# Query transposes written in final column order with one eviction per bank, and key evictions over 128 partitions

**Trace summary.** The page is one execution under the profiler, slowest core; times in us unless marked ns, Lnnn a source line. Parts: engine busy times, 40 slices in busy tenths (PEclk is TensorE's granted clock), DMA queues, the critical chain, the costliest instruction groups (busy, mean ns, idle before and its releaser), DMA issues.

```text
span 247.6 us, 5101 instructions; the slowest of 8 cores (246.2 to 247.6 us)
## 1 busy us (share of the span) xinstructions
PE 234.1 (95%) x1825; PEld 208.5 (84%) x1827; DVE 195.5 (79%) x403; ACT 157.4 (64%) x486; POOL 113.5 (46%) x150
## 2 busy tenths in 40 slices
PE   8999999999999999999999899999499799999995
PEld 3699999997778899999998799998286597669985
DVE  0368988824858999899998999999989999988332
ACT  3477965565758337976479964888667676486110
POOL 0215875670000001265852188884079946679400
PEclk9999999999999999999999999999959999999999
DMA  6999813125000482153134730499920000600002
GB/s 161 291 317 349 265 47 128 49 124 169 4 0 12 158 263 79 58 156 127 44 133 169 215 124 10 109 214 216 366 83 4 0 1 3 254 4 1 3 0 85
DMA packets 16555, 29.70 MB, mean 120 GB/s; under 512 B 1169, under 2 KB 13329, under 8 KB 15506
## 3 DMA queue, kind: packets, MB, share of 16 engines
q1 hardware_dynamic: 16528, 29.38, 38.7%
q10 hardware_dynamic: 2, 0.00, 0.0%
HBM read 28.86 MB, written 0.52 MB: 119 GB/s over the span
## 4 chain that ended last, share of the span: by engine, by line
PE 59%; DVE 19%; ACT 13%; issue 6%; POOL 2%; DVEq 0%; POOLq 0%; ACTq 0%
PE ps L1323 20%; PE ps L1319 9%; DVE selmask L1084 6%; PE ps L1493 5%; PE ps L1505 4%; PE ps L1478 4%; PE ps L1443 3%; PE ps L1403 3%; DVE w_low L1033 3%; PE ps L1363 2%; PE ps L1282 2%; ACT w_high L802 2%; PE ps L1450 2%; ACT attention L992 2%; ACT junk L789 2%
## 5 line engine op out<-in xcount | busy, mean ns | idle before, releaser
L1323 PE MATMUL ps<-w_high,ht_parts 128*128 128x256 f32 (+1 forms) x384 | 50.2, 283 | 0.0
L1323 PEld LDWEIGHTS ps<-w_high,ht_parts 128*128 128x128 f32 x384 | 46.8, 191 | 0.2
L1084 DVE TENSOR_SCALAR_CACHE_REDUCE selmask<-score,topk_state 128x1024 bf16<-128x1024 f32 x33 | 44.0, 1335 | 1.0
L724 POOL TENSOR_TENSOR w_low<-w_raw,w_high 128x512 fp32r<-128x512 f32 x28 | 38.9, 1388 | 7.7 <-DVE w_high L1026 6.0
L693 POOL TENSOR_SCALAR ssq<-ssq 128x1 f32<-128x1 f32 (+2 forms) x24 | 7.4, 310 | 63.6 <-ACT va L823 54.7
L1323 PE MATMUL ps<-w_low,ht_parts 128*128 128x256 f32 (+1 forms) x192 | 26.5, 281 | 0.2 <-DVE w_low L1033 0.2
L789 ACT ACTIVATE junk<-ps 128x64 bf16<-128x64 f32 (+2 forms) x74 | 16.7, 243 | 14.3 <-PE ps L1323 14.2
L1033 DVE TENSOR_TENSOR w_low<-w_raw,w_high 128x1024 fp32r<-128x1024 f32 (+1 forms) x20 | 23.7, 1216 | 2.2 <-ACT w_high L802 2.2
L1323 PEld LDWEIGHTS ps<-w_low,ht_parts 128*128 128x128 f32 x192 | 24.3, 192 | 0.4 <-DVE w_low L1033 0.4
L1323 PE MATMUL ps<-w_high,hq_parts 128*128 128x256 f32 (+1 forms) x160 | 21.8, 289 | 0.1
L1021 DVE SCALAR_TENSOR_TENSOR x_in<-x_in,cmp_buffers,g_bcast 128x1024 f32<-128x1024 f32 x9 | 11.5, 1282 | 13.0 <-POOL cmp_buffers L694 13.0
(11 more groups left out here) (196 smaller groups left out, 535.9 us busy)
## 6 DMA issues: line engine op xcount, KB each, us to landing
w_raw<-in_w_chunks SPq DMA_DIRECT2D x16, 1024.0 KB, 7.3
x_in<-in_x SPq DMA_DIRECT2D x8, 512.0 KB, 11.4
attention<-in_lines SPq DMA_DIRECT2D x8, 256.0 KB, 7.8
w<-in_w_cmp SPq DMA_DIRECT2D x1, 1024.0 KB, 5.8
wo_raw<-in_w_chunks SPq DMA_DIRECT2D x1, 1024.0 KB, 7.0
w_raw<-in_w_narrow SPq DMA_DIRECT2D x1, 896.0 KB, 11.4
attention<-in_lines SPq DMA_DIRECT2D x4, 192.0 KB, 7.5
x_in<-in_xq SPq DMA_DIRECT2D x1, 512.0 KB, 12.2
```

The lines of the kernel that those rows point to most:

```text
L724: nc.gpsimd.tensor_tensor(lo.bitcast(F32R), raw, hi, ALU.subtract).then_inc(s_wlo_pool, 1)
L1084: then(nc.vector.tensor_scalar(selmask[:, :], score, at, start, op, ALU.add, accum_out=into))
L1323: last = mm(bank[:, 0:w.shape[1]], h.bitcast(F32R), w, start=begin, stop=end)
```

**Timings so far.**

| what | value |
|---|---|
| median of 3 executions | 250.68 us (250.67 to 250.9) |
| profiled execution, own time | 249.38 us |
| its span on the slowest core (core 3) | 247.6 us |
| spans of the 8 cores | 246.2 to 247.6 us |
| granted TensorE clock of core 3 | 0.993 |
| busy: TensorE / VectorE / ScalarE / GpSimd | 95% / 79% / 64% / 46% of the span |

**Reference program.**

```python
h = rms_norm(x, norm_g[l])
proj = h @ w_in[l]
q_a = rms_norm(q_a.reshape(B, L, N_HEADS_A, HEAD_DIM), q_norm_a[l])     # 8 heads of 64
k_a = rms_norm(k_a, k_norm_a[l])                                        # 2 key groups of 64
...
logits = jnp.einsum('bqgrd,bqkgd->bqgrk', qa, k_sel).astype(jnp.float32) * ATTN_SCALE
...
y = jnp.concatenate([o_a * jax.nn.silu(z_a), o_b * jax.nn.silu(z_b)], axis=-1)
x = x + y @ w_out[l]
```

**Change tried.** The transposes of a query unit write the bank with a strided view, so that the bank holds (r, h, j), the order of the stored queries. ScalarE then makes the high part in one operation of 128x512 instead of four of 128x128, and VectorE the low part likewise; there are four such units (qb.0, qb.1, qa.0, qa.1). The key evictions of ScalarE stay two per bank, each of 256 columns (64 for the compressed keys), but over all 128 partitions instead of a group's own 64; VectorE's low parts of the keys, which overwrite the other group's partitions, are as before.

```diff
@@ ScalarE, tr_out
                 elif kind in ("qb", "qa"):
                     g = G_QA if kind == "qa" else G_QB
-                    for h in range(HG):
-                        last = nc.scalar.activation(q_st[kind[1]][:, 0, a, :, h, :].bitcast(F32R),
-                                                    bank[:, h * P:(h + 1) * P].rearrange("p (r j) -> p r j", r=NR),
-                                                    ACT.Copy, scale=gain[:, g:g + 1])
+                    last = nc.scalar.activation(q_st[kind[1]][:, 0, a, :, :, :].bitcast(F32R),
+                                                bank.rearrange("p (r h j) -> p r h j", r=NR, h=HG),
+                                                ACT.Copy, scale=gain[:, g:g + 1])
...
                     for g in range(NG):
-                        own = slice(g * HD, (g + 1) * HD)
-                        last = nc.scalar.activation(dst[own, g, :].bitcast(F32R), bank[own, 0:dst.shape[2]], ACT.Copy,
-                                                    scale=gain[own, col:col + 1])
+                        last = nc.scalar.activation(dst[:, g, :].bitcast(F32R), bank[:, 0:dst.shape[2]], ACT.Copy,
+                                                    scale=gain[:, col:col + 1])
@@ VectorE, tr_low
-                    for h in range(HG):
-                        hi, lo = (q_st[kind[1]][:, part, a, :, h, :] for part in range(2))
-                        last = nc.vector.scalar_tensor_tensor(
-                            out=lo.bitcast(F32R), in0=bank[:, h * P:(h + 1) * P].rearrange("p (r j) -> p r j", r=NR),
-                            scalar=gain[:, g:g + 1], in1=hi, op0=ALU.mult, op1=ALU.subtract)
+                    hi, lo = (q_st[kind[1]][:, part, a, :, :, :] for part in range(2))
+                    last = nc.vector.scalar_tensor_tensor(
+                        out=lo.bitcast(F32R), in0=bank.rearrange("p (r h j) -> p r h j", r=NR, h=HG),
+                        scalar=gain[:, g:g + 1], in1=hi, op0=ALU.mult, op1=ALU.subtract)
@@ TensorE, tr
-                    srcs = [q_dup[:, m % 2, h, :, :].rearrange("p two d -> p (two d)") for h in range(HG)]
+                    by_rows = bank.rearrange("p (r h j) -> p h r j", r=NR, h=HG)
+                    for h in range(HG):
+                        last = transpose(by_rows[:, h, :, :], q_dup[:, m % 2, h, :, :].rearrange("p two d -> p (two d)"), eye)
+                    last.then_inc(s_tp, 1)
+                    return
```

**Predicted.** VectorE's fixed order, gapless from about 141 us to attention, was taken as the bound. Three query units at 0.44 us gave 1.3 us, all else zero: 250.7 - 1.3 = 249.4 us, range 248.4 to 250.6.

**Effect.** Run time went down by 1.4%.

| | before | changed |
|---|---|---|
| median | 250.69 us (250.67 to 250.9, 4 executions) | 247.0 us (246.63 to 247.17, 4 executions) |
| ratio, 95% interval | | 0.9862 (0.983 to 0.9895) |
| profiled execution, own time | 249.38 us | 246.97 us |
| its span on the slowest core | 247.6 us (core 3) | 245.2 us (core 4) |
| busy: TensorE / VectorE / ScalarE / GpSimd | 95 / 79 / 64 / 46% | 96 / 80 / 62 / 46% |

The kernel is 3.7 us faster; 1.3 us had been forecast. The two profiled spans differ by 2.4 us only, so the medians hold something more that this pair of profiles doesn't show.

A forecast was written before the change was run, and what follows sets the result against it.

The forecast's parts named there:

- VectorE works without a gap from 141 us to attention: VectorE before attention: each microsecond saved there starts attention earlier, down to about 1.9 us; three query units give 1.3 us.
- The 0.44: VectorE's saving per query unit: four low-part operations of 1.13 us together become one, priced at 0.687 us.
- The saving of the fourth unit: The query unit ahead of VectorE's gapless stretch: its saving on VectorE ends in a wait, so nothing was counted.
- ScalarE's shorter operations bring the inputs a little earlier: ScalarE's four query operations become one of about 0.62 us; inputs come earlier and stay ahead of VectorE; counted as nothing.
- The key evictions keep their count and their columns: ScalarE's key evictions, now over all 128 partitions: same count and columns, so given zero.
- The strided write of the bank by TensorE costs nothing: TensorE's query transposes: they add nothing if the strided bank is written as fast as the plain one.
- The way to the other side: Strided transposes three times as long: 2.7 us more on TensorE against 1.3 gained, 252.1 us; slower by over 0.2%: 0.13.
- The row of eight at 171.73 us: Eight TensorE transposes taking 1.36 us, read as those of the last two query units to price the slower case.
- Most of the gain lasts to the end: Behind attention's start VectorE stays dense some 45 us more and TensorE ends in work following from it; most gain lasts.

**Why the prediction was right in its direction and wrong in its size.**

The prediction was 249.4 us (248.4 to 250.6), a gain of 1.3 us; measured were 247.0 us and 3.7. The main cause of the 3.7 us is that attention starts 2.3 us earlier: the stretch from ScalarE's first per-head norm to VectorE's first row-minimum read of attention shrank from 83.1 to 80.8 us on every core. The prediction priced one half of that, VectorE's own 1.1 us, and put the 1.2 us that ScalarE gives at nothing; with 2.3 in place of 1.3 its sum would have been 248.4 us. The other 1.4 us go with TensorE's clock on the slowest core.

- *VectorE works without a gap from 141 us to attention, and its shorter query operations start attention earlier: 3 units x 0.44 us = 1.3 us.* Right in mechanism, a little high in size. The 0.44 took the 0.687 us of a plain two-input operation (`TENSOR_TENSOR`) of 128x512 for the new operation; the one with a gain took 0.75, and by distances between starts a unit went from 1.04 to 0.67 us. The saving of the fourth unit did end in a wait, as forecast: VectorE waited 0.39 us for ScalarE behind it, and not at all when it was in four operations again. With VectorE's operations put back into fours alone, the stretch lengthened by 1.1 us, 3 x 0.37.
- *ScalarE's shorter operations bring the inputs a little earlier; counted as nothing.* This step failed. The gapless work of VectorE began with the low part of a block of weights (139.33 us), for whose high part it had waited 0.24 us on ScalarE, and 1.02 us at the one before (131.96 us). The saving of ScalarE ahead of them therefore moved the whole gapless block: VectorE came 1.2 us earlier to it. With the query operations of ScalarE alone back in fours, 0.4 us of the stretch was lost (the median, 247.8 us, was 0.8 us higher).
- *The key evictions keep their count and their columns, and are worth zero.* Failed too, and it is the larger part of the missing term: a pair of 256 columns held ScalarE 0.98 us over two halves of the partitions and 0.71 over all 128. With the keys alone changed, the stretch shrank by 0.75 us and the median went from 250.74 to 249.4 us; with only the keys put back, it grew by 0.7 us and the median was 247.6 us, 0.6 above the changed kernel's. With one of the pair on partitions 0 to 63 and the other on all 128, the next operation came 0.72 us behind the pair's start: what costs is an operation that starts at partition 64 next to one that starts at 0, not the width.
- *The strided write of the bank by TensorE costs nothing.* Right: the 16 transposes of the queries took 272 ns each, before and after, and the four of a unit 0.60 us. The way to the other side, transposes three times as long, did not come about. The row of eight at 171.73 us, taken there for the last two query units, is that of the gates; the query transposes are rows of four before it.
- *Most of the gain lasts to the end.* Right in the two profiles: what follows the first row-minimum read is 70.5 to 71.0 us on every core of both.
- *Not in the prediction: TensorE's clock.* The median before was 250.7 us, but the profiled execution that the prediction rested on took 249.38. In nine of nine executions of it timed beside the experiments the slowest core had a mean clock of 0.979 and a span of 248.8 to 249.2 us, in the median 1.4 us more than the slowest core without it. The profile of the kernel with the keys alone changed shows what such a core does: it falls to 1.2 GHz a second time some 20 us into attention and takes 72.6 us behind the row-minimum read against 70.4 to 70.6 on the others. With the new query layout (banks in the final column order), in 15 executions of four kernels, no core's mean was below 0.986. So 3.7 is 1.2 (ScalarE) + 1.1 (VectorE) + 1.4 (clock), the last as the difference that is left and of the size that these spans give; the one profile of the kernel before with a second fall is from another chip. TensorE was busy for only 2.42 of 4 us in the slice ahead of the second fall, against 3.15 in the same slice of a core without it; but a core of the first profile before, with 2.26 of 4 us in a like place, didn't fall. Which part of the change keeps it away, and why, stays open: the runs show only that with the keys alone (attention 0.75 us earlier) it was there in five of five executions, and with each variant with the new layout (attention 1.2 us or more earlier) in none of these 15. Nor does it explain all of the run with the keys alone, whose median fell by 1.3 us for 0.75 us of stretch. It isn't gone for good either: on another chip, with a lower clock also at 90 to 120 us, two cores of a variant with the new layout had it again.

On the keys, a rule fits what was measured. The Trainium skill, page "VectorE: DVE Perf Modes", section "Two Vector instructions with no wait between them", says for VectorE that an instruction is held until all earlier ones have finished when its input or output starts in another group of 32 partitions than that of the instruction which last read or wrote the same memory. The runs here show the same on ScalarE: 0.98 us a pair with starts at 0 and 64, 0.71 and 0.72 us with both at 0.

**What to carry to other kernels.**

Price an operation by the distance from its start to the next start on its engine, before and after, and count a split of the partitions into halves as a cost: on ScalarE, evictions that start at partitions 0 and 64 in turn didn't overlap here, 0.98 us a pair against 0.71. Before giving a saving zero because its engine isn't the busy one, look at what ended the idle time just ahead of the gapless block; here 0.24 and 1.02 us of waiting on ScalarE decided that its saving counted, 1.2 us of it. And compare the profiled execution with the median: 249.4 against 250.7 us said that a part of the time might not be in the trace.

**What the runs showed of the hardware.**

- ScalarE overlaps neighbouring operations by 0.1 to 0.3 us, but not across a step from partition 0 to 64 or back: a pair of 64x256 on the two halves holds it 0.98 us, a pair of 128x256 0.71, and one of 64x256 and one of 128x256, both from partition 0, 0.72.
- TensorE writes transposes through a view with runs of 32 float32 columns as fast as contiguous ones, 272 ns for 128x128 (16 of them before and after).
- A TensorE that ran at the lower clock at the start of attention could fall a second time some 10 us after recovering; a core with it took 2 us longer behind the first row-minimum read, on five cores in three profiles (72.5 to 72.7 us against 70.4 to 71.1). What decides whether it comes isn't shown.
